# Hybrid attention and recurrence encoder on eight cores: the first tiles behind each norm multiplied row block by row block

### Which function is being tuned?

```python
for i in range(DEPTH):
    mod = c_act @ ada_w[i] + ada_b[i]
    sh1, sc1, g1, sh2, sc2, g2 = [m[:, None, :] for m in jnp.split(mod, 6, axis=-1)]
    h = rmsnorm(x, norm1_w[i]) * (1.0 + sc1) + sh1
    ...
    x = x + g1 * y                                  # y: attention or hgrn2, with its w_out
    h = rmsnorm(x, norm2_w[i]) * (1.0 + sc2) + sh2
    x = x + g2 * conv_ffn(h, ffn_w_in[i], ffn_conv_w[i], ffn_conv_b[i], ffn_w_out[i])
return rmsnorm(x, final_norm_w)

# conv_ffn
u = h @ w_in                                        # 1024 -> 2 x 2816
u = sum(up[:, j:j + S] * conv_w[j] for j in range(CONV_W)) + conv_b
a, b = u[..., :D_FF], u[..., D_FF:]
return (jax.nn.silu(a) * b) @ w_out
# hgrn2, its end
o = rmsnorm(o, g_norm).reshape(B, S, D_MODEL) * jax.nn.silu(g)
return o.astype(h.dtype) @ w_out
```

### What was edited?

Behind each norm the weights of the first three tiles are waited for, and then each row block, as it comes, is multiplied with all three, into three PSUM banks; behind the gated output it is two tiles. The three tiles are then done together, where they were done one after the other. In the waits in front, and at two places of the start-up, PE multiplies ones by ones into a bank that nobody reads (`keep_busy`: 8 to 10 products of 128x128, f32). The output projection's banks come in another order for that. `unit_pe` has its two lots of nine behind `ada.row_columns(pe, 0, ...)` and `ada.row_columns(pe, 1, ...)`.

```diff
+        def keep_busy(pe, ps, n):
+
+            for _ in range(n):
+                pe.matmul(ps[:, 0:P], ones[:], ones[:], start=True, stop=True)
...
@@ unit_pe @@
                 ada.row_columns(pe, 0, COLS_PS)
+                keep_busy(pe, bank(5), 9)
                 ada.row_unit(pe, 2, ROWS_PS)
...
                 ada.row_columns(pe, 1, COLS_PS)
+                keep_busy(pe, bank(5), 9)
                 piece(T_Q, 0)
@@ unit_out_pe @@
                 ada.row_columns(pe, 9, bank(5))
+                keep_busy(pe, bank(7), 9)
@@ OutProjection @@
                 def ps(self, n):
-                    return bank(n % 4)[:, 0:self.w]
+                    return bank((0, 3, 1, 2)[n % 4] if self.inputs is not None else n % 4)[:, 0:self.w]
...
+                    def first_two():
+                        for n in range(2):
+                            ws.wait(pe, self.base + n)
+                        for k in range(KT):
+                            self.ready(pe, k)
+                            for n in range(2):
+                                ins = pe.matmul(self.ps(n), ws.raw(self.base + n)[:, k], self.inputs[:, k], start=(k == 0),
+                                                stop=(k == KT - 1))
+                                if k == KT - 1:
+                                    ins.then_inc(ws.done, 1)
+
+                    if self.inputs is not None:
+                        keep_busy(pe, bank(3), 9)
+                        first_two()
...
                     for n in range(KT - 2, KT):
                         self.norm.pe_total(pe, n)
+                    if self.inputs is not None:
+                        keep_busy(pe, bank(7), 8)
@@ Ffn @@
+                    def first_three():
+                        jobs = [(self.tile("ab"[side], f), self.up_ps(f, side)[:, 0:self.span])
+                                for f, side in ((0, 0), (0, 1), (1, 0))]
+                        for n, _ in jobs:
+                            ws.wait(pe, n)
+                        for k in range(KT):
+                            pe.wait_ge(self.norm.in_ready, k + 1)
+                            for n, ps in jobs:
+                                if self.full:
+                                    ins = pe.matmul(ps, ws.raw(n)[:, k], in_full[:, k], start=(k == 0), stop=(k == KT - 1))
+                                else:
+                                    ins = product(pe, ps, n, self.lo - REACH, self.span, ks=(k,))
+                                if k == KT - 1:
+                                    ins.then_inc(ws.done, 1)
...
-                        up(f, 0)
-                        up(f, 1)
+                        if f >= 2:
+                            up(f, 0)
+                        if f >= 1:
+                            up(f, 1)
@@ rec_pe @@
+                def first_f_jobs():
+                    for h in range(3):
+                        ws.wait(pe, T_F + h)
+                    for k in range(KT):
+                        pe.wait_ge(n_rec.in_ready, k + 1)
+                        for h in range(3):
+                            ins = product(pe, bank(h)[:, 0:local], T_F + h, halo, local, ks=(k,))
+                            if k == KT - 1:
+                                ins.then_inc(ws.done, 1)
...
-                for h in range(H):
+                keep_busy(pe, bank(7), 10)
+                first_f_jobs()
+                for h in range(3, H):
                     f_job(h)
```

More of the change, by code:

```diff
@@ L1163, in unit_pe @@
                 setup.tensor(pe)
-                for _ in range(WARM):
-                    pe.matmul(bank(2)[:, 0:P], ones[:], ones[:], start=True, stop=True)
+                keep_busy(pe, bank(2), WARM)
                 pe.wait_ge(s_rows_f, 1)
@@ L1608, in pe @@
                         if self.inputs is not None:
-                            ready = (lambda k: self.ready(pe, k)) if n == 0 else None
-                            product_full(pe, self.ps(n), ws.raw(self.base + n), self.inputs, ready)\
-                                .then_inc(ws.done, 1)
+                            if n >= 2:
+                                product_full(pe, self.ps(n), ws.raw(self.base + n), self.inputs).then_inc(ws.done, 1)
                         else:
@@ L1682, in up @@
                             pe.wait_ge(self.conved, 2 * f + side - 3)
-                        in_ready = self.norm.in_ready if f == 0 and side == 0 else None
                         ps = self.up_ps(f, side)[:, 0:self.span]
                         if self.full:
-                            ready = (lambda k: pe.wait_ge(in_ready, k + 1)) if in_ready is not None else None
-                            ins = product_full(pe, ps, ws.raw(n), in_full, ready)
+                            ins = product_full(pe, ps, ws.raw(n), in_full)
                         else:
-                            ins = product(pe, ps, n, self.lo - REACH, self.span, in_ready)
+                            ins = product(pe, ps, n, self.lo - REACH, self.span)
                         ins.then_inc(ws.done, 1)
@@ L1711, in down @@
                         ins.then_inc(ws.done, 1)
+                    def first_three():
[12 more added lines that the diff above has]
+                                    ins.then_inc(ws.done, 1)
+                    first_three()
                     for f in range(FT):
@@ L1889, in f_job @@
                     bank_free(h)
-                    product(pe, bank(h % 4)[:, 0:local], T_F + h, halo, local, n_rec.in_ready if h == 0 else None)\
-                        .then_inc(ws.done, 1)
+                    product(pe, bank(h % 4)[:, 0:local], T_F + h, halo, local).then_inc(ws.done, 1)
+                def first_f_jobs():
[7 more added lines that the diff above has]
+                                ins.then_inc(ws.done, 1)
                 def own_job(r, n):
```

### What does the profiler show before the change?

One profiled execution on the slowest core, in us unless ns is written; L12 is line 12 of the kernel. 1 busy time (PEld: TensorE's weight loads), 2 busy tenths in 40 slices (PEclk: granted clock), 3 DMA queues, 4 the chain that ended last, 5 costly groups with the idle time before them and its releaser, 6 DMA issues.

```text
span 611.6 us, 11487 instructions; the slowest of 8 cores (602.7 to 611.6 us)
## 1 busy us (share of the span) xinstructions
PE 558.8 (91%) x4662; PEld 525.5 (86%) x4662; DVE 419.7 (69%) x771; ACT 275.5 (45%) x538; POOL 24.2 (4%) x22
## 2 busy tenths in 40 slices
PE   7568985997989999999999799899989899999994
PEld 5257863886989999999999799899979899999994
DVE  3754996557989998989986765868967455523233
ACT  4533475445545555545456779613421222112213
POOL 1010110250000000000000000000000000000000
PEclk9889989897999999999999799999989899999998
DMA  8997696994698987985674163599848999999811
GB/s 243 338 335 241 236 300 182 333 305 183 224 307 305 307 316 242 312 296 173 206 212 169 35 206 105 191 331 299 316 172 272 340 305 331 332 316 296 305 52 39
DMA packets 36254, 153.05 MB, mean 250 GB/s; under 512 B 3937, under 2 KB 5473, under 8 KB 30050
## 3 DMA queue, kind: packets, MB, share of 16 engines
q1 hardware_dynamic: 36050, 151.59, 75.2%
q10 hardware_dynamic: 144, 0.66, 0.4%
HBM read 151.70 MB, written 0.52 MB: 249 GB/s over the span
## 4 chain that ended last, share of the span: by engine, by line
PE 69%; DVE 14%; DMA 7%; ACT 4%; issue 2%; SPq 1%; POOL 0%; DVEq 0%; ACTq 0%
PE ps L446 26%; PE ps L455 18%; PE ps L1706 9%; PE ps L1701 6%; DMA ada_raw<-in_ada_rows 5%; DMA w_raw<-in_w 3%; DVE w_hi_lo L416 2%; PE ps L598 2%; PE ps L514 2%; PE ps L649 1%; DVE ada_acc L584 1%; DVE AT L2104 1%; PE ps L464 1%; PE ps L1924 1%; DVE unit_row_max L1472 1%
## 5 line engine op out<-in xcount | busy, mean ns | idle before, releaser
L446 PEld LDWEIGHTS ps<-in_hi_lo,w_hi_lo 128*128 128x128 f32 x1488 | 179.6, 198 | 23.4 <-issue 11.2
L446 PE MATMUL ps<-in_hi_lo,w_hi_lo 128*128 128x234 f32 (+3 forms) x1488 | 186.8, 285 | 13.6 <-DVE w_hi_lo L416 5.2
L416 DVE TENSOR_TENSOR w_hi_lo<-w_raw,w_hi_lo 128x1024 fp32r<-128x1024 f32 x95 | 114.6, 1225 | 22.0 <-ACT w_hi_lo L411 21.8
L411 ACT ACTIVATE w_hi_lo<-w_raw 128x1024 fp32r<-128x1024 f32 x100 | 102.7, 1050 | 15.8 <-PE ps L446 11.0
L455 PE MATMUL ps<-in_full,w_late 128*128 128x130 f32 x832 | 100.3, 278 | 2.0 <-DVE in_full L675 1.9
L455 PEld LDWEIGHTS ps<-in_full,w_late 128*128 128x128 f32 x832 | 97.1, 193 | 2.9 <-issue 2.1
L1745 ACT ACTIVATE ua<-ps,vec 128x232 f32<-128x232 f32 (+1 forms) x44 | 22.0, 501 | 136.7 <-PE ps L455 63.8
L1706 PE MATMUL ps<-g_hi_lo,w_hi_lo 128*128 128x232 f32 x528 | 62.5, 274 | 2.4 <-DVE g_hi_lo L1778 2.4
L1706 PEld LDWEIGHTS ps<-g_hi_lo,w_hi_lo 128*128 128x128 f32 x528 | 60.6, 192 | 2.8 <-issue 2.7
L1788 DVE SCALAR_TENSOR_TENSOR ua<-ps,vec,ua 128x232 f32<-128x232 f32 (+1 forms) x44 | 17.7, 402 | 45.3 <-ACT ua L1745 45.2
L1701 PE MATMUL ps<-g_full,w_late 128*128 128x128 f32 x352 | 42.5, 275 | 0.0
(11 more groups left out here) (196 smaller groups left out, 640.7 us busy)
## 6 DMA issues: line engine op xcount, KB each, us to landing
w_raw<-in_w SPq DMA_DIRECT2D x108, 512.0 KB, 5.3
w_late<-in_w SPq DMA_DIRECT2D x82, 512.0 KB, 8.2
ada_raw<-in_ada_rows SPq DMA_DIRECT2D x20, 1024.0 KB, 13.5
ada_raw<-in_ada SPq DMA_DIRECT2D x16, 1024.0 KB, 7.2
ada_late_raw<-in_ada SPq DMA_DIRECT2D x12, 1024.0 KB, 7.2
x<-in_x_first ACTq DMA_DIRECT2D x1, 640.0 KB, 6.7
x<-in_x_first SPq DMA_DIRECT2D x1, 640.0 KB, 7.5
out<-x SPq DMA_DIRECT2D x2, 256.0 KB, 3.2
```

Source lines behind the costliest of these rows:

```text
L411: act.activation(w_hi[n % W_RING], self.raw(n), ACT.Copy).then_inc(self.hi_ready, 1)
L416: eng.tensor_tensor(w_lo[n % W_RING], self.raw(n), w_hi[n % W_RING].bitcast(F32), ALU.subtract).then_inc(ready, 1)
L446: ins = pe.matmul(ps, a[s][:, k], b[:, k, cut], start=(k == 0 and j == 0), stop=(k == KT - 1 and j == 2))
```

### What were the times without the change?

| | |
|---|---|
| runs | 615.18 us median of 3 (614.42 to 634.08) |
| profiled execution | 612.9 us; span of its slowest core 611.6 us |
| spans of the 8 cores | 602.7 to 611.6 us |
| granted PE clock, mean over the span | 0.957 to 0.966 of full |
| PE busy | 91% of the span |
| VectorE (DVE) busy | 69% |
| ScalarE (ACT) busy | 45% |
| chain that ended last | PE 69%, DVE 14%, DMA 7%, ACT 4%, issue 2% |
| HBM read | 151.70 MB, 249 GB/s over the span |

### Faster or slower?

Change in run time: -0.81%.

With the change the kernel takes 0.9919 times as long as before, 95% interval 0.9896 to 0.9941: 5.0 us less of 615.64 us, 3.6 to 6.4 us by the interval. The ratio compares runs in which no die ran at a lowered clock (their median with the change is 610.5 us); in four of the 13 runs with the change one die did, and they took 626.6 to 636.8 us. The profiled execution took 607.58 us, its slowest core spans 606.3 us, and the granted clock, averaged over the eight cores, is 0.978 where it was 0.962.

What follows compares the result with a forecast made beforehand. The prediction took PE to bound the forget tiles and second FFN, and VectorE or ScalarE to limit gains elsewhere. Terms of 1, 3, 1.5, 2.5 and 0.5 us summed to 8.5 us, giving 606.7 us, range 600.5 to 612.

Steps and rivals of the forecast that it cites:

- a change within 2%: Whole kernel: time within 2% of before, chance 0.78; faster by over 2% 0.18, slower by over 2% 0.04.
- the five terms: Predicted gains: first FFN 1 us, recurrence 3, gated output 1.5, second FFN 2.5, products of ones with start-up 0.5.
- Recurrence: Forget tiles: PE bounds them; at most 5.4 us to win, then ScalarE with splits and loads takes over; 3 us.
- Second FFN: Behind its norm: 96 products exceed full speed by 2.9 us, PE waits for little else behind; 2.5 us won.
- First FFN: Behind its norm: third tile could end 5 us sooner, but the first down tile waits for VectorE; 1 us won.
- Gated output: Behind it: 48 products exceed full speed by 2.3 us, the ada sums on VectorE follow; 1.5 us won.
- The ones: In the waits ahead and the start-up: products of ones fit the waits and hold the clock up; 0.5 us.
- The danger named: At the four places: ones meet a low clock, hold back row blocks, some 3 us lost behind each; 628 us.

### Why the prediction came out as it did

The kernel takes 0.9919 times as long (0.9896 to 0.9941), 5.0 us less; 8.5 us less had been forecast, to 606.7 us in a range of 600.5 to 612, with a change within 2% as the likeliest case. The measured 610.5 us lie in the range, near its slow end; the split among the places was wrong. Two of the five terms had the wrong sign, and the start-up won more than was counted; that the total stayed in the range is in part luck.

The main cause of the gain is the joint form (each row block multiplied with three tiles as it comes) together with the products of ones (matmuls that do nothing but keep PE busy in a wait), at the two places where PE bounds the work: the recurrence's forget tiles, 26.1 to 21.5 us on the mean of the eight cores, and the first three tiles of the second FFN, 8.4 to 5.5. With the joint products alone the kernel measured 1.0038 (1.0014 to 1.0061), slower than before; with the products of ones alone 0.9955 (0.9917 to 0.9993); with both 0.9919. By places, the joint products alone took 23.0 us at the forget tiles and 7.2 at the second FFN, but 3.1 us more than before in the first FFN's head; the ones alone took 27.0 and 7.3. What joins the two halves is the clock. Without ones PE idles 1.9 to 2.9 us ahead of a norm's first block and the joint products can start at the low level: three tiles of the second FFN took 7.26 us on core 3 without the ones and 5.81 with them, and 5.60 where the ones themselves ran at full speed; at the recurrence five of eight cores had a lowered clock without the ones and none with them. Without the joint form the clock falls behind the ones: with three products for each row block PE did 18 matmuls in 4 us at a granted clock of 0.50 (1.2 GHz), with nine 38 matmuls at 1.00 (2.4 GHz), at the same place of the recurrence. The Trainium skill, TensorE: Matmul & The Clock Gate, Part 1 (the HAM clock gate), has the clock gate in one of two states, 1.2 GHz when PE has been idle and 2.4 GHz when it is busy. On the levels the trace agrees: its stretches are at 0.50 and 1.00, with values between only where a stretch holds a change. But the clock was low also where PE never waited over 0.72 us at a time, as with the ones alone.

Point by point, in us of the mean of the eight cores:

- Recurrence, 3 us counted, as PE bounds the forget tiles and ScalarE and its loads take over. The tiles take 21.5 instead of 26.1 us, 4.6 won, and 1.4 are given back up to the gated output, where PE waits 1.0 us for a weight load (0.3 before) and 2.4 us for split weights (1.8 before). Net 3.2: right.
- Second FFN, 2.5 us counted. 5.5 instead of 8.4 us, 2.9 won, and it reaches the FFN's end, since the rest of the FFN takes 114.4 us in every kernel: right.
- First FFN, 1 us counted, PE to arrive early and wait for VectorE. The mechanism was right (VectorE's run from first tap to first gated product is 12.42 us as before, and PE waits 4.6 us), but the term has the wrong sign: 1.5 us are lost. What the forecast left out is that a wait is not free. At its end the clock falls, and the 24 products behind it take 4.54 us instead of 2.84 on core 3. With 20 products of ones in that wait they took 2.92 us, and most of the loss was gone at the third down tile (38.9 us for the stage, where the whole change has 40.0 and the kernel before 38.5). Of these 1.1 us some 0.4 were left at the recurrence's first product. The Trainium skill, TensorE: Matmul & The Clock Gate, HAM oscillation, has PE fall back in a wait between groups of products; the granted clock of 0.66 over the 5 us behind this wait, against 1.00 with the ones in it, agrees.
- Gated output, 1.5 us counted from the excess of its first 48 products over full speed on core 3. This is the step that failed most. The excess was won (7.73 to 5.6 us on core 3, 7.15 to 5.6 on the mean core), but 1.0 us of the mean is the clock's, as the ones alone brought it to 6.20. The stage as a whole became 1.4 us longer, 24.9 instead of 23.5. The forecast had named the ada sums on VectorE as what follows, and did not follow them: in the five traces with the joint form there PE waits 1.0 to 1.7 us on the mean core for the ada sums and for ScalarE's squares, in the four without it 0.0 to 0.3. On core 3 that is 2.38 us for the last sum, the clock falls, and the products of ones behind it take 3.62 instead of 1.95 us and end 1.7 us after the first normed block was there. With the two tiles one after another again the stage took 23.1 us and the kernel 0.9824 of before (0.9791 to 0.9856), 606.6 us, faster than with the whole change. The slow ones are not all of it: where they met the full clock on all cores, the stage still took 23.9 us with the joint form (the kernel with 20 more ones in the first FFN) and 22.6 one by one (the kernel with the first FFN one by one too).
- The ones, 0.5 us of their own with the start-up. The start-up alone won 1.6 us, and 1.4 with the ones alone, and the larger share of their worth is inside the other terms. Treating the two halves of the change as a sum was the second error.
- The danger named, ones that meet a low clock, did happen, at two of the six places and not on every core: ahead of the second FFN on five cores (3.16 to 3.62 us instead of 1.95), and at the first place of the start-up on two (3.5 and 3.8 us instead of 2.2). Ahead of the second FFN the first row block then had to wait for them, but the joint products behind them ran at full speed but for core 2 and core 3 (5.99 and 5.81 us instead of 5.60). The 628 us put on that danger are 0.8 us more than four times 3 us on top of the 615.2 of before give.

The joint form pays at two places and costs at two. With only the recurrence and the second FFN joint, and all ones kept, the kernel measured 0.9846 (0.9815 to 0.9878), 605.5 us, below the whole change. What stays open is the exact link at the gated output: that the joint form delays VectorE's first addition (3.63 us behind the first product instead of 2.65, core 3), and with it the squares, the sums and their loads, is read from two traces and was not isolated. Nor do the times tell whether undoing the joint form in the first FFN as well adds to undoing it at the gated output: 605.5 and 606.6 us, with ratios that overlap.

### What carries over to other kernels?

Fill an in-order engine's gaps only where that engine is what the stretch behind waits for; where another engine follows, finishing two or three tiles together wins little and can buy a wait, as at the gated output, where PE then waited 1.0 to 1.7 us instead of 0.3 at most. Count what such a wait does to TensorE's clock: in the first FFN 4.6 us of it made the next 24 products 1.7 us longer. And time the parts of a change each alone before adding them up: here the joint products alone made the kernel 0.4% slower, the ones alone 0.45% faster, and both together 0.8% faster. A single core can mislead: core 3 had a full clock at the recurrence without any ones, and the longest wait of all at the gated output.

### What did the runs show of the hardware?

With the ones alone the granted clock fell to 0.50 not only in waits but also in a stretch of the recurrence whose waits were 0.72 us and less: 14 matmuls in the 4 us ahead of it, three for each row block, directly behind 20 that had kept it at full (core 3; all eight cores fell there). At the same place 38 or 39 matmuls in 4 us, nine for each row block, held 1.00.

The same wait does not have the same effect on every core. With the joint products alone PE waited 2.94 us ahead of the recurrence's first block on all eight; on three of them the next 72 products took 8.3 us at the full clock, on five 9.9 to 11.2.

Products that do nothing take about twice their time at the low clock: 16 of them took 1.95 us at 1.00, and 3.62 us behind a 2.38 us wait, in a stretch where the clock was 0.50, longer than the 1.89 us gap they were to fill.
